# A decoder block on one core: first projection by chunks, router from un-normalised rows, gate and residual inside the block sums

## The diff under test

- Start: the conditioning bias is loaded into four rows of a cleared tile and no longer broadcast over 128 partitions. The first projection tile takes the scaled chunks of the normalised input one by one, in the order in which they are made.
- Router: tile 1 of the mix is made in two column halves, each with its own gate and residual. The un-normalised rows are transposed and scaled by the column scale alone; the row factor is applied to the logits, and the shift enters as its own product with the router weights, added to the bias. The normalised rows, which the gather reads, are made by ScalarE after the top-expert exponentials. Membership and the two rank matrices are bfloat16. The first one-hot is made right after the ranks, ahead of the block tables.
- Blocks: a block's result is evicted by VectorE, multiplied with the gate row, where ScalarE copied it. The second-layer biases are multiplied with the gate row once. In the last pair of experts, four products with the identity add the residual to the sums.
- End: the squares are taken from the sums by halves, with the square-root table loaded ahead; scaling and output go by halves.

```diff
-    sched += [("mix", i) for i in range(KD // 2)] + [("mix_tile", 1, 0), ("second_norm", 0), ("mix_tile", 1, 1)]
-    sched += [("logits", 0), ("gate_rows", 1), ("second_norm", 1), ("logits", 1), ("router",)]
+    sched += [("mix", i) for i in range(KD // 2)] + [("mix_half", 0), ("second_norm", 0), ("mix_half", 1)]
+    sched += [("logits", 0), ("second_norm", 1), ("logits", 1), ("gate_rows", 1), ("router",)]
...
+        ones = sb("ones", [P, P], BF16)
+        lower = sb("lower", [P, P], BF16)
...
-                        sp.wait_ge(y_psum, prev)
+                        sp.wait_ge(y_psum, sp.snap(prev + 1))
...
             for s in range(TT):
-                sp.wait_ge(final_done, s + 1)
-                sp.dma_start(out[s * P:(s + 1) * P, :], otmp[:, s, :]).then_inc(out_done, 16)
-            sp.wait_ge(out_done, 16 * TT)
+                for half in range(2):
+                    part = slice(half * HD, (half + 1) * HD)
+                    sp.wait_ge(final_done, 2 * s + half + 1)
+                    sp.dma_start(out[s * P:(s + 1) * P, part], otmp[:, s, part]).then_inc(out_done, 16)
+            sp.wait_ge(out_done, 16 * 2 * TT)
...
-            def t_tile(bank, col, w, n0):
-                for k in range(KD):
+            def t_tile(bank, col, w, n0, first=False):
+                order_ = (2, 0, 3, 1, 6, 4, 7, 5) if first else range(KD)
+                for i_, k in enumerate(order_):
+                    if first:
+
+                        pe.wait_ge(n_first[k // 2 % 2], (k // 4) * 2 + k % 2 + 1)
                     last = mm(bank[:, col:col + T], w[:, k, n0:n0 + P], nT[:, k, :],
-                              start=(k == 0), stop=(k == KD - 1), skip_group_check=True)
+                              start=(i_ == 0), stop=(i_ == KD - 1), skip_group_check=True)
...
+            def mix_half(half):
+
+                for k in range(KD):
+                    w = ring[:, loads[("mix", k // 2)][0], :].rearrange("p (k n) -> p k n", n=D)
+                    last = mm(PJ[half][:, :], merged[:, k, P:2 * P], w[:, k % 2, half * HD:(half + 1) * HD],
+                              start=(k == 0), stop=(k == KD - 1), skip_group_check=True)
+                    if half and k % 2:
+                        last.then_inc(mix_chunk, 1)
+                if half == 0:
+                    last.then_inc(mix_tile0, 1)
             def second_norm(s):
-                pe.wait_ge(ntok_done, 2 + s)
-                pe.wait_ge(ntok_act, 1 + s)
+                for half in range(2):
+                    pe.wait_ge(h_done, 2 * s + half + 1)
+                    if s:
+                        pe.wait_ge(n_scaled[half], 1)
+                    for k in range(4 * half, 4 * half + 4):
+                        last = tr(SC[half][:, (k % 4) * P:(k % 4 + 1) * P], xres[:, s, k * P:(k + 1) * P], ident[:, :])
+                    last.then_inc(h_turned, 1)
+
...
+            def shift_logits():
                 pe.wait_ge(cols_done, 2)
-                if s:
-                    for n_ in range(2):
-                        pe.wait_ge(n_scaled[n_], 2)
                 for k in range(KD):
-                    last = tr(SC[k // 4][:, (k % 4) * P:(k % 4 + 1) * P], ntok[:, s, k * P:(k + 1) * P], ident[:, :])
-                last.then_inc(h_turned, 1)
+                    last = mm(PT[1][:, T:T + NE], bcol[:, 1, k:k + 1].to_broadcast([P, P]), wr[:, k, :], start=(k == 0), stop=(k == KD - 1),
+                              skip_group_check=True)
+                last.then_inc(shift_turned, 1)
...
+                    shift_logits()
...
-            def add_block(tiles):
-
-                for s in tiles:
+            def add_half(s, half):
+
+                return mm(ACC[s][half][:, :], GT[64 * half:64 * half + 64, s * P:(s + 1) * P],
+                          ysb[64 * half:64 * half + 64, :], start=False, stop=False,
+                          tile_position=(64 * half, 0), skip_group_check=True)
+
+            def add_residual():
+
+                for s in range(TT):
                     for half in range(2):
-                        last = mm(ACC[s][half][:, :], GT[64 * half:64 * half + 64, s * P:(s + 1) * P],
-                                  ysb[64 * half:64 * half + 64, :], start=False, stop=False,
-                                  tile_position=(64 * half, 0), skip_group_check=True)
-                return last
+                        mm(ACC[s][half][:, :], ident[:, :], xres[:, s, half * HD:(half + 1) * HD],
+                           start=False, stop=False, skip_group_check=True)
             pe.wait_ge(moe_in, 16 * 6)
             pe.wait_ge(gatesT_done, 1)
+            pe.wait_ge(ntok_act, 1)
             gather(1, first=True)
...
+                with pe.If(pair > NE // 2 - 2):
+                    add_residual()
...
+            act.wait_ge(modrow_clear, 1)
             for j in range(4):
-                act.dma_start(modrow[32 * j:32 * j + 32, :, :],
-                              ada_b.rearrange("(a p j n) -> a p j n", a=1, p=3, j=4)[:, :, j, :].to_broadcast([32, 3, 512])
-                              ).then_inc(adab_in, 16)
+                act.dma_start(modrow[32 * j:32 * j + 1, :, :],
+                              ada_b.rearrange("(a p j n) -> a p j n", a=1, p=3, j=4)[:, :, j, :]).then_inc(adab_in, 16)
...
                     s = item[1]
-                    act.wait_ge(h_done, s + 1)
+                    act.wait_ge(cols_done, 2)
+                    act.wait_ge(h_turned, 2 * s + 1)
+                    for k in range(4):
+                        last = A(nT[:, k, s * P:(s + 1) * P], SC[0][:, k * P:(k + 1) * P], ACT.Copy,
+                                 scale=scol[:, 1, k:k + 1])
+                    last.then_inc(n_scaled[0], 1)
+                    act.wait_ge(h_done, 2 * s + 2)
                     A(sqs, xres[:, s, :], ACT.Square, accum_out=ssq[:, s:s + 1]).then_inc(ssq_done[1], 1)
                     act.wait_ge(var_done[1], s + 1)
                     A(std[:, s:s + 1], ssq[:, s:s + 1], ACT.Sqrt).then_inc(std_done[1], 1)
-
-                    act.wait_ge(rstd_done, s + 1)
-                    A(ntok[:, s, HD:], xres[:, s, HD:], ACT.Copy, scale=rstd[:, s:s + 1]).then_inc(ntok_act, 1)
-                    act.wait_ge(h_turned, s + 1)
-                    for k in range(4):
-                        last = A(nT[:, k, s * P:(s + 1) * P], SC[0][:, k * P:(k + 1) * P], ACT.Identity,
-                                 bias=bcol[:, 1, k:k + 1], scale=scol[:, 1, k:k + 1])
-                    last.then_inc(n_scaled[0], 1)
...
+                    act.wait_ge(rstd_done, 2)
+                    for s in range(TT):
+                        last = A(ntok[:, s, :], xres[:, s, :], ACT.Copy, scale=rstd[:, s:s + 1])
+                    last.then_inc(ntok_act, 1)
...
-                act.wait_ge(y_psum, num)
-                A(ysb, XB[:, :], ACT.Copy).then_inc(y_copied, 1)
             each_block(act, expert_block)
+            act.wait_ge(eps_made, 1)
+            A(nmax[:, 0:1], std[:, 0:1], ACT.Sqrt)
             for s in range(TT):
-                act.wait_ge(h_done, TT + 1 + s)
-                A(sqj[:, s, :], xres[:, s, :], ACT.Square, accum_out=ssq[:, s:s + 1]).then_inc(ssq_done[0], 1)
-            for s in range(TT):
+                for half in range(2):
+                    act.wait_ge(added, 2 * s + half + 1)
+                    last = A(sqj[:, s, half * HD:(half + 1) * HD], ACC[s][half][:, :], ACT.Square,
+                             accum_out=half_ssq[:, s, half:half + 1])
+                last.then_inc(ssq_done[0], 1)
                 act.wait_ge(var_done[0], 2 + s)
-                A(std[:, s:s + 1], ssq[:, s:s + 1], ACT.Sqrt).then_inc(std_done[0], 1)
+                A(std[:, s:s + 1], ssq[:, s:s + 1], ACT.Sqrt, scale=1.0 / D, bias=eps_col).then_inc(std_done[0], 1)
...
+            dve.memset(modrow[:], 0.0).then_inc(modrow_clear, 1)
...
                 elif kind == "second_norm":
                     s = item[1]
-                    if s == 0:
-                        dve.wait_ge(mix_tile0, 1)
-                    else:
-                        dve.wait_ge(mix_chunk, KD // 2)
                     for half in range(2):
-                        ins = tt_(ntok[:, s, half * HD:(half + 1) * HD], (OB, PJ)[s][half][:, :],
-                                  rg1[:, half * HD:(half + 1) * HD], ALU.mult)
-                    link(ins)
-                    tt_(xres[:, s, :], xres[:, s, :], ntok[:, s, :], ALU.add).then_inc(h_done, 1)
+
+                        if s == 0:
+                            dve.wait_ge(mix_tile0, 1)
+                        elif half == 0:
+                            dve.wait_ge(mix_tile0, 2)
+                        else:
+                            dve.wait_ge(mix_chunk, KD // 2)
+                        part = slice(half * HD, (half + 1) * HD)
+                        link(tt_(ntok[:, s, part], (OB, PJ)[s][half][:, :], rg1[:, part], ALU.mult))
```

(166 more changed lines are left out.)

5 lines of the change are left out of this document (1 added, 4 removed).

## The program it belongs to

```python
c_act = silu(c)
sh1, sc1, gt1, sh2, sc2, gt2 = split(c_act @ ada_w + ada_b)     # six rows of 1024
n = rms_norm(h, norm1_g) * (1 + sc1) + sh1                      # h: 256 tokens x 1024
h = h + (1 + gt1) * token_mixer(n)                              # projections, attention, mLSTM, @ w_out
n = rms_norm(h, norm2_g) * (1 + sc2) + sh2
# moe_ffn: logits = n @ w_router + b_router; top 4 of 32 experts; softmax of their logits = gate
#   per expert e: hc = n[tokens of e] @ w1[e] + b1[e]; act = clamped SwiGLU(hc); y = act @ w2[e] + b2[e]
#   each y is weighted by its gate and summed into its token
h = h + (1 + gt2) * moe_ffn(n)
return rms_norm(h, final_g)
```

## The kernel as it stood

| What | Value |
|---|---|
| Measured time, median of 3 | 1317.4 us (1317.06 to 1318.55) |
| Profiled execution: own time / span | 1321.57 us / 1319.8 us |
| Mean granted TensorE clock | 0.919 of full |
| Busy: PE / DVE / ACT / POOL | 84% / 25% / 17% / 7% of the span |
| HBM read / mean rate | 463.47 MB / 352 GB/s |
| Chain of waits, by engine | PE 46%, DMA 27%, SPq 21%, DVE 3%, issue 3%, ACT 1% |

### Its profile

How to read it: one execution, slowest core, us unless ns; L and a number is a source line. 1 busy time by engine, 2 the same in 40 slices (tenths; PEclk the granted TensorE clock), 3 DMA queues, 4 the chain that set the end, 5 groups by cost and what they waited for, 6 DMA issues and landing times.

```text
span 1319.8 us, 18758 instructions
## 1 busy us (share of the span) xinstructions
PE 1107.4 (84%) x6056; PEld 446.5 (34%) x6057; DVE 326.5 (25%) x726; ACT 223.9 (17%) x377; POOL 86.5 (7%) x102
## 2 busy tenths in 40 slices
PE   4999999995999999999776777777887797788895
PEld 1887777752333333333211111111221121122231
DVE  1135531324222121322212111111221121111134
ACT  1124543102011111111111111111111111111112
POOL 3000935210000000000000000000000000000000
PEclk9899999996999999999988788888988898889998
DMA  9992765645599999599999999999999999999993
GB/s 342 280 364 64 269 210 192 256 145 221 212 416 417 418 417 370 219 417 416 417 417 417 417 417 417 417 416 416 416 416 418 417 417 417 417 417 417 416 382 139
DMA packets 108208, 464.88 MB, mean 352 GB/s; under 512 B 15700, under 2 KB 35288, under 8 KB 72344
## 3 DMA queue, kind: packets, MB, share of 16 engines
q1 hardware_dynamic: 107128, 462.49, 88.3%
q0 software_dynamic: 576, 1.26, 0.4%
q10 hardware_dynamic: 480, 0.79, 0.2%
HBM read 463.47 MB, written 1.05 MB: 352 GB/s over the span
## 4 chain that ended last, share of the span: by engine, by line
PE 46%; DMA 27%; SPq 21%; DVE 3%; issue 3%; ACT 1%; DVEq 0%; ACTq 0%
DMA stage<-in_exp_w_dram 25%; SPq L526 19%; PE PJ L716 9%; PE SC L1172 9%; PE PJ L1243 7%; PE PJ L1144 3%; PE PJ L722 2%; PE SC L1181 2%; DMA stage<-in_ada_w_dram 2%; PE PT L1189 2%; PE PJ L989 2%; PE OB L1189 1%; PE PJ L1152 1%; PE OB L1012 1%; PE PJ L1012 1%
## 5 line engine op out<-in xcount | busy, mean ns | idle before, releaser
L1172 PE MATMUL SC<-stage 128*32 128x512 f32 (+1 forms) x2240 | 418.9, 704 | 159.2 <-DMA stage<-in_exp_w_dram 122.7
L1172 PEld LDWEIGHTS SC<-stage 128*32 128x32 f32 (+1 forms) x2240 | 94.9, 125 | 472.3 <-DMA stage<-in_exp_w_dram 309.0
L1243 PE MATMUL PJ<-stage 128*32 128x512 f32 (+1 forms) x1120 | 169.4, 595 | 0.5 <-DMA stage<-in_exp_w_dram 0.5
L1887 DVE TENSOR_SCALAR stage<-SC 128x512 f32<-128x512 f32 x35 | 24.2, 692 | 523.4 <-PE SC L1172 523.4
L716 PE MATMUL PJ<-nT,stage 128*128 128x256 f32 x512 | 118.1, 391 | 2.2 <-DVE nT L1588 2.2
L716 PEld LDWEIGHTS PJ<-nT,stage 128*128 128x128 f32 x512 | 99.3, 196 | 17.6 <-issue 3.7
L1491 ACT ACTIVATE stage<-stage 128x512 f32<-128x512 f32 x35 | 22.0, 630 | 485.3 <-DVE stage L1887 485.3
L1243 PEld LDWEIGHTS PJ<-stage 128*32 128x32 f32 (+1 forms) x1120 | 47.7, 119 | 119.8 <-issue 114.6
L1144 PE MATMUL PJ<-ntok,stage 128*64 128x512 f32 x288 | 80.3, 683 | 4.3 <-DVE stage L1846 4.3
L682 POOL TENSOR_TENSOR stage<-stage 128x512 f32<-128x512 f32 x56 | 70.1, 1282 | 135.1 <-ACT stage L1341 134.5
L1496 ACT ACTIVATE stage<-PJ 128x512 f32<-128x512 f32 x35 | 20.9, 597 | 229.4 <-PE PJ L1243 229.4
(11 more groups left out here) (331 smaller groups left out, 761.0 us busy)
## 6 DMA issues: line engine op xcount, KB each, us to landing
stage<-in_exp_w_dram SPq DMA_DIRECT2D x384, 1024.0 KB, 20.5
stage<-in_ada_w_dram SPq DMA_DIRECT2D x24, 1024.0 KB, 8.6
stage<-in_w_in_dram SPq DMA_DIRECT2D x19, 1024.0 KB, 9.0
stage<-in_w_out_dram SPq DMA_DIRECT2D x4, 1024.0 KB, 6.5
stage<-in_w_in_dram SPq DMA_DIRECT2D x8, 256.0 KB, 5.0
stage<-in_w_up_nsa_dram SPq DMA_DIRECT2D x1, 2048.0 KB, 7.9
stage<-in_w_up_ml_dram SPq DMA_DIRECT2D x1, 2048.0 KB, 8.1
xres<-in_x_dram SPq DMA_DIRECT2D x1, 1024.0 KB, 15.9
```

What stands on the lines that cost most here:

```text
L1172: last = mm(out_, lhs[:, 0:n], quarter(rows, q), tile_position=(0, col), skip_group_check=True, **flags)
L1243: last = mm(XB[r0:r0 + n, :], lhs, weights(ch, (k % 2) * D + half * HD, (k % 2) * D + (half + 1) * HD), start=first, stop=final, tile_posi ...
```

## A guess before measuring

The experts' weight stream at 417 GB/s was taken to set the pace from about 355 us, so only its beginning and the tail count. Start 3, router 4.5 and tail 5.5 sum to 13 us: 1304.5 us, range 1300 to 1311.

## On the chip

The kernel now needs 1.4% less time.

The changed kernel takes 1300.36 us (median of 4 runs, 1297.84 to 1303.44) against 1317.97 us (1317.06 to 1320.91) for the kernel before: ratio 0.9862, 95% interval 0.984 to 0.9883. That is 17.6 us less (15.4 to 21.1 by the interval); 13 were forecast. The profiled execution is the slowest of the four (1303.44 us, span 1301.7), so its losses are not all typical.

What follows compares the result with a forecast made beforehand.

Steps and rivals of the forecast that it cites:

- the start: Before the mixers: bias broadcast gone and first projection begun on the first chunk, 1.5 us each, 3 together.
- the router: From tile 1's evacuation to the first gather: 1 us to the logits, about 0.5 and 3 further on, together 4.5.
- the tail: First multiply to end of last scaling, 11.0 us before: gate multiplies, residual adds and table load leave, 5.5 us saved.
- the blocks: Inside the experts' blocks transfers set the pace, so engine work saved there is worth nothing: 0.
- the size of the bias broadcast: At the start: the broadcast leaves the transfers and the last conditioning chunk lands a little earlier, 1.5 us.
- The first projection by chunks: At the start: the projection, held to 36.23 for all eight scaled chunks, starts on the first one, 1.5 us.
- the net of the stretch from evacuation to logits: Router, 302.89 to 313.45: rms chain leaves, shift product and ScalarE's square and root enter, 1 us gained.
- the shift product: Router, ahead of the logits: enters the stretch at 3 us, estimated as sixteen weight loads of 0.19 us.
- ScalarE's square and root: Router: they enter the stretch ahead of the logit copy; no size of their own, within the net 1 us gained.
- The second step: Router after the logits: bfloat16 rank product saves about 0.5, first gather not waiting for block tables about 3 more.
- The four products that add the residual: In the blocks: 3.5 us of products run while TensorE waits for weights, cost 0.
- The eviction on VectorE: Blocks: expected off the chain; as rival, 0.69 us ahead of the activation holds 35 blocks, 24 us, 1328 us; slower 0.03.

## Review

### Why the prediction was right in its places and too small in its sizes

The forecast was 13 us, 1304.5 us, of which 3 at the start, 4.5 at the router, 5.5 in the tail and nothing in the blocks. Measured were 17.6 us, and 0.9862 of the 1317.4 it started from is 1299.2, just below the range of 1300 to 1311. The direction and the places were right; two terms were mis-sized, the start and the router. Put alone into the old kernel they gave 4.1 and 3.9 us more than forecast. That the whole missed by only 4.6 is in part luck: it gave 3.2 less than its three parts add up to, a difference that the intervals do not tell from 0.

**The main cause of the measured outcome** is a shorter way to the first expert block, which the stream of weights carries to the end, and a shorter tail. In the traces the first gather comes 15 us earlier (322.9 to 308.0 us) and the part from the last gather on is 6.1 us shorter (26.0 to 19.9). Put into the old kernel one by one, the start took 7.1 us off, the router 8.4 and the gate and tail 5.3.

**The start, forecast 3 us, was worth 7.** The step that failed is the size of the bias broadcast: I put it at 1.5 us, without working it out; it was worth about 4 at the last conditioning chunk. With the broadcast, the transfer engines moved 343 GB/s from 8 to 20 us, without it 414, full in both. The token rows were used at 18.5 us and 14.5 us, and the last conditioning chunk came 3.9 us earlier. With the broadcast alone put back into the changed kernel, and issued just as late, the token rows were used at 18.8 us, the rate was 335 GB/s and that chunk ended 4.6 us later. The total of that kernel rose by 1.1 us only, within the scatter, so the 4 us are shown for the start and not for the total. The traces agree with the Trainium skill, page "DMA: Bandwidth & Descriptors", section "Issuing engines are not separate DMA queues": transfers issued by different engines share the same 16 DMA engines and interleave. ScalarE's bias and the token rows on SyncE's queue did so here.

**The first projection by chunks, forecast 1.5 us, gave 1.7, and in some executions the clock on top.** With the wait for all chunks put back, the projection started at 32.25 us and not at 30.57. With that one wait as the only difference, the first 48 products took the same 12.1 us. What I left out is the clock in them: after 2.2 us of idle time they took 12.1 to 13.4 us in four executions, after 0.5 to 0.7 us 10.4 in three and 12.1 in one. The shorter wait and the higher clock go together there, and one being the cause of the other is not shown. The Trainium skill, page "TensorE: Matmul & The Clock Gate", section "What's actually happening", says that how many of a kernel's first products run at the lower clock varies from one execution to the next. The 10.4 and 12.1 us of the same code show the same in the course of a kernel.

**The router, forecast 4.5 us, was worth 8.** The step that failed is the net of the stretch from evacuation to logits, forecast at 1 us and measured at 4.26 (10.56 to 6.30). The norm's chain of square, root and scaling left this stretch as forecast, 2.65 us. Against it I charged the shift product (the shift times the router weights) with 3 us; it took 1.97, half of it beside VectorE's evacuation, so the transposes waited 1 us. I left out that evacuation and residual by halves take 1.1 us off, that the gap from the transposes to the logits product got shorter (1.60 to 0.87 us), with one VectorE instruction and four ScalarE copies that start on the first half, and that TensorE, which now has that product to do before them, runs the transposes in 1.04 us and not 1.77 and the logits product in 0.64 and not 1.08, at a granted clock of 1.00 and not 0.56 and 0.50. ScalarE's square and root did delay the logit copy, by 0.6 us. The second step was right: gather after logits went from 9.48 to 5.66 us, 3.8 against 3.5 forecast, because the first one-hot no longer waits for the block tables, and because the bfloat16 rank products bring the ranks 1.6 us after the membership and not 2.1. The router put alone into the old kernel shows both numbers and takes 8.4 us off.

**The tail was right:** from the last gather to the end of the last scaling 5.5 us less, as forecast, and 0.6 more, not forecast, from there to the end, where the output goes out by halves. Put alone into the old kernel, gate and tail took 5.3 us off.

**The blocks were right, nearly.** The four products that add the residual took 3.7 us while TensorE had weights in hand, and it was waiting for transfers again at 1236.40. From the changed kernel's timeline:

```profile
1223.37 1.98 PE L1223 MATMUL PT<-xres,ident 128*128 128x512 f32 x4 [0.74 <-issue]
1225.18 1.88 PE L1223 MATMUL OB<-xres,ident 128*128 128x512 f32 x4
1226.99 8.86 PE L1200 MATMUL SC<-stage 128*64 128x512 f32 x40
1236.40 1.94 PE L1200 MATMUL SC<-stage 128*64 128x512 f32 x8 [0.54 <-DMA stage<-in_exp_w_dram]
```

The eviction on VectorE, forecast as the strongest way to a slower kernel (24 us), cost at most 0.9 us from first to last gather with gate and tail alone in the old kernel, and 0.4 of that where TensorE sets the pace.

**What stays open.** The three parts alone add up to 20.8 us, the whole gave 17.6. The intervals allow equality (15.4 to 21.1 for the whole), and the profiled execution of the whole lost over 4 us in the stream (973.8 us from first to last gather) that four other kernels with the same router did not (969.2 to 969.5). Against the kernel that differs in the first projection's wait alone, 2.1 us of it are lost by the fifth gather and 2.5 more at the thirteenth, where the transfers resume after the dip in their rate. Whether the whole change loses this regularly was not settled.

### What to carry to other kernels

Where a late stage is bound by a stream that begins once and is then carried, look for time before its beginning and after its end; inside it even 3.7 us of new products were free. A small broadcast load beside large ones is to be priced by the rate of the stretch it shares, not by its bytes: 0.79 MB moved the last conditioning chunk by 4 us here. New work on a waiting engine is worth placing beside another engine's evacuation: here half of 1.97 us was hidden, and the products behind it ran at a granted clock of 1.00 in every execution.

### What the runs showed of the hardware that was not expected

- Full transfer engines do not mean the full rate: with share 1.02 in each, 12 us moved 343 and 335 GB/s with the broadcast and 414 without.
- With an idle time of half a microsecond directly before them, and 1.1 us of small products in the 2.3 us since the last conditioning product, the same 48 products ran at a granted clock of 1.00 in two executions (10.4 us) and partly at 0.50 in another (12.1 us, mean 0.86). A group of 32 projection products in the mixers likewise took 7.1 or 8.7 to 8.8 us. Single kernels scattered by 1.6 to 5.6 us over four runs, so differences of 1 to 2 us were read from landmarks in the traces, not from totals.
